# x loaded a second time as rows of tokens, its squares summed on ScalarE

**Trace summary.** How to read it: one execution, slowest core, us unless ns; L and a number is a source line. 1 busy time by engine, 2 the same in 40 slices (tenths; PEclk the granted TensorE clock), 3 DMA queues, 4 the chain that set the end, 5 groups by cost and what they waited for, 6 DMA issues and landing times.

```text
span 377.0 us, 6385 instructions; the slowest of 8 cores (375.5 to 377.0 us)
## 1 busy us (share of the span) xinstructions
PE 367.2 (97%) x2526; PEld 342.0 (91%) x2526; DVE 265.0 (70%) x403; ACT 215.0 (57%) x348; POOL 40.0 (11%) x52
## 2 busy tenths in 40 slices
PE   6999999999999999999999999999999999999994
PEld 5888888898999999999999999999999998888883
DVE  2694569658776687555699999998888888345421
ACT  3862795786545545444577667666656665434312
POOL 0002104201321240100232000000000000000001
PEclk9999999999999999999999999999999999999999
DMA  6999433343866515665464556665545554555302
GB/s 175 316 300 273 150 111 111 120 160 124 250 163 189 167 60 165 198 199 169 168 193 143 169 170 218 206 193 195 193 170 181 190 190 167 174 206 176 116 0 111
DMA packets 19326, 65.29 MB, mean 173 GB/s; under 512 B 2272, under 2 KB 3424, under 8 KB 19168
## 3 DMA queue, kind: packets, MB, share of 16 engines
q1 hardware_dynamic: 19152, 64.87, 54.6%
q10 hardware_dynamic: 144, 0.01, 0.0%
HBM read 63.82 MB, written 1.05 MB: 172 GB/s over the span
## 4 chain that ended last, share of the span: by engine, by line
PE 81%; ACT 6%; DVE 6%; issue 3%; DMA 2%; POOL 1%; SPq 0%; POOLq 0%; ACTq 0%; DVEq 0%
PE ps L743 77%; DVE w_lo L447 2%; ACT scratch L307 2%; PE ps L791 2%; DMA w_raw<-weights 2%; ACT w_hi L301 2%; ACT squares L311 1%; DVE operand_c L476 1%; PE ps L792 1%; POOL normed L702 1%; DVE scratch L469 1%; ACT operand_c L313 1%; PE ps L918 0%; POOL r_v L696 0%; DVE ws_split L643 0%
## 5 line engine op out<-in xcount | busy, mean ns | idle before, releaser
L447 DVE TENSOR_TENSOR w_lo<-w_raw,w_hi 128x1024 fp32r<-128x1024 f32 x112 | 138.8, 1241 | 73.4 <-ACT w_hi L301 72.9
L301 ACT ACTIVATE w_hi<-w_raw 128x1024 fp32r<-128x1024 f32 x112 | 118.0, 1055 | 95.0 <-PE ps L743 90.9
L743 PE MATMUL ps<-operand_a,w_hi 128*128 128x258 f32 x768 | 138.4, 282 | 0.0
L743 PEld LDWEIGHTS ps<-operand_a,w_hi 128*128 128x128 f32 x768 | 119.0, 189 | 0.0
L743 PE MATMUL ps<-operand_a,w_lo 128*128 128x258 f32 x384 | 108.8, 283 | 0.0
L743 PE MATMUL ps<-operand_b,w_hi 128*128 128x258 f32 x448 | 82.2, 284 | 0.0
L743 PEld LDWEIGHTS ps<-operand_a,w_lo 128*128 128x128 f32 x384 | 72.4, 189 | 0.0
L743 PEld LDWEIGHTS ps<-operand_b,w_hi 128*128 128x128 f32 x448 | 69.3, 189 | 0.1
L743 PE MATMUL ps<-operand_b,w_lo 128*128 128x258 f32 x224 | 63.2, 282 | 0.0
L743 PE MATMUL ps<-w_hi,operand_a 128*128 128x512 f32 x186 | 58.9, 395 | 2.0 <-DVE w_lo L557 2.0
L743 PE MATMUL ps<-w_hi,operand_c 128*128 128x512 f32 x176 | 55.6, 395 | 0.0
(11 more groups left out here) (88 smaller groups left out, 296.6 us busy)
## 6 DMA issues: line engine op xcount, KB each, us to landing
w_raw<-weights SPq DMA_DIRECT2D x112, 512.0 KB, 3.6
x<-x_t SPq DMA_DIRECT2D x8, 192.0 KB, 7.8
w_raw<-weights SPq DMA_DIRECT2D x4, 256.0 KB, 6.8
row<-v_bias SPq DMA_DIRECT2D x1, 1024.0 KB, 10.2
out<-scratch SPq DMA_DIRECT2D x4, 256.0 KB, 2.2
b_s<-gate_bias SPq DMA_DIRECT2D x1, 520.0 KB, 13.2
row<-out_gain SPq DMA_DIRECT2D x1, 512.0 KB, 7.5
ws<-gate_w SPq DMA_DIRECT2D x1, 256.0 KB, 10.6
```

The lines of the kernel that those rows point to most:

```text
L301: nc.scalar.activation(w_hi[:, p % SPLIT, :], w_raw[:, p % RAW, :], ACT.Copy).then_inc(w_hi_ready, 1)
L447: nc.vector.tensor_tensor(w_lo[:, p % SPLIT, :], w_raw[:, p % RAW, :], w_hi[:, p % SPLIT, :].bitcast(f32), ALU.subtract).then_inc(w_ready, 1)
L743: mm = nc.tensor.matmul(out_ap, left[l], right[r], start=first and n == 0, stop=last and n == 2)
```

**Starting point.**

| | before |
|---|---|
| time, median of 3 runs | 379.06 us (379.01 to 395.25) |
| profiled execution: its time, its span | 378.73 us, 377.0 us |
| spans of the eight cores | 375.5 to 377.0 us |
| TensorE, matmuls busy | 367.2 us, 97% of the span |
| VectorE busy | 265.0 us, 70% |
| ScalarE busy | 215.0 us, 57% |
| GpSimd busy | 40.0 us, 11% |
| HBM read | 63.82 MB |
| chain that ended last, TensorE's share | 81% |

**Task.**

```python
def rms_norm(x, g):
    return x * lax.rsqrt(jnp.mean(x * x, axis=-1, keepdims=True) + EPS) * g

h = rms_norm(x, a_norm_g)
u, v = jnp.split(gelu(h @ w_in + b_in), 2, axis=-1)           # 2 x 2048 columns
v = rms_norm(v, v_norm_g)
v = einsum('gts,bcsgd->bctgd', tril(w_s), chunks_of_128(v)) + b_s
x = x + (u * v) @ w_out
h = rms_norm(x, ffn_norm_g)
g, v = jnp.split(causal_conv3(h @ w_up) + conv_b, 2, axis=-1) # 2 x 2816 columns
x = x + (silu(g) * v) @ w_down
return rms_norm(x, final_norm_g)
```

**Change tried.** x is given to the program a second time, as three tiles of 128 tokens by 1024 features, and loaded behind panels 5, 6 and 7 of the weights into the place of the squares. ScalarE squares each tile and sums along its rows in the same instruction, the first behind its split of panel 7, the other two behind that of panel 8. The eight squares of transposed tiles, VectorE's four additions of squares, and the call of TensorE's sum over the partitions (three matmuls in the program, six in the trace) are gone. VectorE takes the mean of the sums right away, in its pass for panel 5; the spreading product stays behind TensorE's seventh panel.

```diff
--- before.py
+++ after.py
@@ -20,7 +20,7 @@
 PANEL = 1024
 
 
-def program(nc, x_t, weights, params, gate_bias, gate_w, v_bias, out_gain, out):
+def program(nc, x_t, x_rows, weights, params, gate_bias, gate_w, v_bias, out_gain, out):
     f32 = mybir.dt.float32
     f32r = mybir.dt.float32r
     ACT = mybir.ActivationFunctionType
@@ -58,7 +58,7 @@
     RAW, SPLIT = 4, 4
     HALVED = 2
     WARM_UP = 11
-    SUM_AFTER = 5
+    SPREAD_AFTER = 6
     MIX_LAG = 4
     LATE_MIX = 2
     EARLY = 12
@@ -96,7 +96,7 @@
 
         U_RING = 6
         scratch = sb("scratch", [P, max(KT * CH * P, CH * COLS + U_RING * WIDE)])
-        x_sq = scratch[:, 0:KT * CH * P].rearrange("p (k n) -> p k n", k=KT)
+        x_tok = scratch[:, 0:CH * D].rearrange("p (c n) -> p c n", c=CH)
         v_tiles = scratch[:, 0:2 * CH * COLS].rearrange("p (i c n) -> p i c n", i=2, c=CH)
         V_HOME = (0, 1, 1, 0)
         u = scratch[:, CH * COLS:CH * COLS + U_RING * WIDE].rearrange("p (i n) -> p i n", i=U_RING)
@@ -131,6 +131,7 @@
         diag = sb("diag", [P, WIDE])
         r_wide = sb("r_wide", [P, 2, WIDE])
         minus_half = sb("minus_half", [P, CH])
+        ss_x = sb("ss_x", [P, CH])
         ss_v = sb("ss_v", [P, GROUPS, CH])
         ss_pair = sb("ss_pair", [P, 2, CH])
         ss_sum = sb("ss_sum", [P, CH])
@@ -155,7 +156,7 @@
         Z_BANKS = O_BANKS[:6]
         D_BANKS = (O_BANKS[6:], O_BANKS[2:4])
 
-        SUM_BANKS, NORM_BANKS = (6, O_BANKS[6]), (7, O_BANKS[7])
+        SUM_BANK, NORM_BANKS = O_BANKS[6], (7, O_BANKS[7])
 
         def v_bank(f, c):
             return V_BANKS[f][c]
@@ -193,8 +194,8 @@
         ws_masked = sem("ws_masked")
         xg_hi_ready = sem("xg_hi_ready")
         xg_ready = sem("xg_ready")
+        x_tok_loaded = [sem(f"x_tok_loaded{c}") for c in range(CH)]
         x_squared = sem("x_squared")
-        x_summed = sem("x_summed")
         sums_done = sem("sums_done")
         mean_ready = sem("mean_ready")
         root_ready = sem("root_ready")
@@ -248,6 +249,7 @@
         V_TILES = GROUPS * CH
         DRAIN_BEFORE = {7: (0, 1), 8: (2, 3), 9: (4, 5), 12: (8,), 16: (11,)}
         DRAIN_AFTER = {11: (6, 7), 15: (9, 10)}
+        SQUARES = {3: (0,), 4: (1, 2)}
         BIAS = {7: (0, 1, 2), 8: (3, 4, 5), 11: (6, 7, 8), 15: (9, 10, 11)}
         V_LO = {8: (0, 1), 9: (2, 3), 10: (4, 5), 12: (6, 7), 13: (8,), 16: (9, 10), 17: (11,)}
         H_STEPS = {8: (0,), 9: (1,), 10: (2, 3), 11: (4,), 12: (5,), 13: (6,), 14: (7,)}
@@ -275,6 +277,9 @@
 
                 if p == RAW - 1:
                     sp.dma_start(par[:, 2 * KT:], params[:, 2 * KT:]).then_inc(par_loaded, 16)
+                if 0 <= p - RAW - 1 < CH:
+                    c = p - RAW - 1
+                    sp.dma_start(x_tok[:, c, :], x_rows[c]).then_inc(x_tok_loaded[c], 16)
                 if p == 2 * RAW:
                     sp.dma_start(b_v[:, :], v_bias.partition_broadcast(P)).then_inc(b_v_loaded, 16)
                 if p == 2 * RAW + 1:
@@ -326,8 +331,10 @@
                 act.wait_ge(x_loaded[k], 16)
                 nc.scalar.activation(xg[:, 0, k, :], x[:, k, :], ACT.Copy, scale=g_mix[:, k:k + 1]).then_inc(xg_hi_ready, 1)
 
-            def square_x(k):
-                nc.scalar.activation(x_sq[:, k, :], x[:, k, :], ACT.Square).then_inc(x_squared, 1)
+            def square_x(c):
+                act.wait_ge(x_tok_loaded[c], 16)
+                nc.scalar.activation(x_tok[:, c, :], x_tok[:, c, :], ACT.Square,
+                                     accum_out=ss_x[:, c:c + 1]).then_inc(x_squared, 1)
 
             act.dma_start(par[:, 0:2 * KT], params[:, 0:2 * KT]).then_inc(gains_loaded, 16)
 
@@ -346,7 +353,6 @@
                                          ACT.Copy).then_inc(w_hi_ready, 1)
                 else:
                     split(k)
-                square_x(k)
 
             for p in range(PANELS):
 
@@ -363,12 +369,13 @@
 
                 if SPLIT <= p + SPLIT < KT:
                     x_hi(p + SPLIT)
-                    square_x(p + SPLIT)
 
                 for n in DRAIN_BEFORE.get(p, ()):
                     v_drain(*divmod(n, CH))
                 if p + SPLIT < PANELS:
                     split(p + SPLIT)
+                for c in SQUARES.get(p, ()):
+                    square_x(c)
                 for n in DRAIN_AFTER.get(p, ()):
                     v_drain(*divmod(n, CH))
 
@@ -531,14 +538,6 @@
                     nc.vector.scalar_tensor_tensor(out=into, in0=src[:, tap:tap + TOKENS], scalar=conv_w[:, tap, j:j + 1],
                                                    in1=into, op0=ALU.mult, op1=ALU.add).then_inc(tapped, 1)
 
-            def add_squares(q):
-
-                dve.wait_ge(x_squared, 2 * q + 2)
-                if q > 1:
-                    dve.wait_ge(x_summed, q - 1)
-                nc.vector.tensor_tensor(x_sq[:, 0:2, :], x_sq[:, 0:2, :], x_sq[:, 2 * q:2 * q + 2, :],
-                                        ALU.add).then_inc(x_summed, 1)
-
             def x_lo(k):
                 dve.wait_ge(xg_hi_ready, k + 1)
                 nc.vector.scalar_tensor_tensor(out=xg[:, 1, k, :], in0=x[:, k, :], scalar=g_mix[:, k:k + 1],
@@ -574,8 +573,8 @@
                         gated_lo(i)
 
                 if p == Z0:
-                    dve.wait_ge(sums_done, 2)
-                    mean_of(mean_x2[:, :], ps[:, SUM_BANKS[1], 0:CH], D)
+                    dve.wait_ge(sums_done, 1)
+                    mean_of(mean_x2[:, :], ps[:, SUM_BANK, 0:CH], D)
                     dve.wait_ge(root_ready, 3)
                     spread(r_x2, X2_PARTS)
                 if p == Z0 + 1:
@@ -592,15 +591,14 @@
 
                 if SPLIT <= p + SPLIT < KT:
                     x_lo(p + SPLIT)
-                if p == SUM_AFTER:
-                    dve.wait_ge(sums_done, 1)
-                    mean_of(mean_x[:, :], ps[:, SUM_BANKS[0], 0:CH], D)
-                if p == SUM_AFTER + 1:
+                if p == SPLIT + 1:
+                    dve.wait_ge(x_squared, CH)
+                    mean_of(mean_x[:, :], ss_x[:, :], D)
                     dve.wait_ge(ident_made, 2)
                     dve.wait_ge(root_ready, 1)
                     spread(r_x, WS_PARTS)
                     dve.wait_ge(b_v_loaded, 16)
-                if p == SUM_AFTER + 2:
+                if p == SPREAD_AFTER + 1:
                     dve.wait_ge(norm_spread, 1)
                     nc.vector.tensor_copy(r_wide[:, 0, :], ps[:, NORM_BANKS[0], 0:WIDE]).then_inc(r_wide_ready, 1)
 
@@ -616,11 +614,6 @@
                     gated_lo(AT - MIX_LAG - 3)
                 if p + SPLIT < PANELS:
                     split(p + SPLIT)
-                if p in (0, 2, 3):
-                    add_squares((0, 2, 3).index(p) + 1)
-                if p == SPLIT - 1:
-                    dve.wait_ge(x_summed, Q - 1)
-                    nc.vector.tensor_tensor(x_sq[:, 0, :], x_sq[:, 0, :], x_sq[:, 1, :], ALU.add).then_inc(x_summed, 1)
                 for n in V_LO.get(p, ()):
                     v_lo(*divmod(n, CH))
 
@@ -800,8 +793,8 @@
 
             def v_step(p, f, k, t):
                 for c in range(CH):
-                    if k == 0 and f == 2:
-                        pe.wait_ge(*((mean_ready, 1), (r_wide_ready, 1), (v_biased, 1))[c])
+                    if k == 0 and f == 2 and c:
+                        pe.wait_ge(*((r_wide_ready, 1), (v_biased, 1))[c - 1])
                     if k == 0 and f == 3:
                         pe.wait_ge(v_biased, c + 2)
                     mm = product(ps[:, v_bank(f, c), :], parts(xg, k, slice(c * P, (c + 1) * P)),
@@ -834,10 +827,7 @@
                     pe.wait_ge(xg_ready, k + 1)
                     mm = v_step(k, f, k, f)
                 mm.then_inc(w_used, 1)
-                if k == SUM_AFTER:
-                    pe.wait_ge(x_summed, Q)
-                    sum_squares(SUM_BANKS[0], x_sq[:, 0, :], range(0, CH * P, P))
-                if k == SUM_AFTER + 1:
+                if k == SPREAD_AFTER:
                     pe.wait_ge(diag_ready, CH)
                     spread_norm(NORM_BANKS[0])
 
@@ -898,7 +888,7 @@
                 if j == 0:
                     pe.wait_ge(x2_summed, KT - 1)
                     pe.wait_ge(x2_done, KT)
-                    sum_squares(SUM_BANKS[1], x2_sq[:, 0, :], X2_WINDOWS)
+                    sum_squares(SUM_BANK, x2_sq[:, 0, :], X2_WINDOWS)
                 if j == 1:
                     pe.wait_ge(diag_ready, 2 * CH)
                     spread_norm(NORM_BANKS[1])
@@ -990,7 +980,7 @@
         past = np.full((P, 1), 1.0 if core else 0.0, np.float32)
         maps.append({
             "x_t": np.ascontiguousarray(rows.T.reshape(kt, P, tokens + P).transpose(1, 0, 2)),
-            "weights": weights,
+            "x_rows": np.ascontiguousarray(rows.reshape(-1, P, d)), "weights": weights,
             "params": np.ascontiguousarray(np.concatenate(small + [past], axis=1)),
             "gate_bias": gate_bias, "gate_w": gate_w, "v_bias": v_bias,
```

**Estimate beforehand.** TensorE was taken to bound the kernel in the first 40 us. Removed products gave -0.7 us and a wait for the diagonals +1.9, about +1 us on 379.06: forecast 380.0 us, range 378.0 to 382.0.

**After the run.** Slower: a run takes 0.76% more time than it did.

The changed kernel takes 382.22 us (median of 5 executions) where the kernel before takes 379.06 us; the ratio is 1.0076, 95% interval 1.0053 to 1.0099. It is 0.8% slower. In two of the five executions of each kernel some cores ran at a lower clock (394 to 395 us); the ratio here and those of the experiments leave such executions out, the medians don't. The profiled execution took 382.06 us with spans of 377.4 to 380.3 us by core, against 375.5 to 377.0 us before.

What follows compares the result with a forecast made beforehand.

Steps and rivals of the forecast that it cites:

- The gain of the six products: On TensorE from 32.54 us: the sum's six products leave its queue, so the next panel starts earlier, about 0.7 us gained.
- The four additions of squares: VectorE and ScalarE have idle time early on: fewer additions gain nothing, three wide squares cost about what eight small ones did.
- Panel 8 of the weights lands some 4 us late: In the full transfer queue: 1.57 MB more delays panel 8 about 4 us, ScalarE taking it at about 32.8, not 28.66.
- The diagonals of the norm: Behind TensorE's seventh panel: diagonals ready at about 38.6 us, wanted at 36.7, so TensorE waits about 1.9 us.
- Nothing behind gives that back: After TensorE's wait for diagonals: no later work recovers the 1.9 us, so the sum is -0.7 + 1.9, about +1 us.
- the unlikely case: Queue also delays panels 9 to 11 and bias rows; TensorE waits some 8 us, 387 us; slower by over 2%: 0.03.

**Why the prediction was half right.**

The main cause, stated outright: three transfers of 512 KB stand in a full queue ahead of weight panels that are wanted soon. With those transfers left out the kernel took 378.77 us against 379.25 before and 382.22 with them, and with the same bytes fetched in the feed-forward stage it took 378.94 us.

The forecast was 380.0 us with a range of 378.0 to 382.0, as -0.7 us for work taken off TensorE and +1.9 us for one new wait (which adds up to 380.3).

- **The gain of the six products that TensorE no longer does, 0.7 us.** It fits. Without the transfers the median is 0.5 us under the kernel before, and the mean span of the cores 0.6 us; the interval of the ratio (0.9969 to 1.0006) only just holds no change at all.
- **The four additions of squares that VectorE loses, and ScalarE's three wide squares in place of eight small ones, are worth nothing.** The same run bears it out: they are changed there too.
- **Panel 8 of the weights lands some 4 us late, and ScalarE splits it at about 32.8 us.** It was split at 32.94 us on core 1, 28.66 before. On the eight cores the split came 2.4 to 5.0 us later than before, at 30.3 to 33.0 us. The prediction had the queue move faster than its mean of 295 GB/s; it moved 323 GB/s there, by which the added 1.57 MB would take 4.9 us. That the added transfers delay what is issued behind them agrees with the Trainium skill, DMA: Bandwidth & Descriptors, section "Queues, rings and completion order", by which each DMA engine takes the descriptors of a ring in their order; the bias row, issued behind them, took 14.5 us to land, 10.2 before.
- **The diagonals of the norm are ready at 38.6 us, TensorE wants them at 36.7, a wait of 1.9 us.** TensorE was done at 36.44 us on core 1 and went on with them at 38.08, a wait of 1.64. But the cores differ: 0.3 to 1.8 us on six of them, none on the other two, 0.8 on average.
- **"Nothing behind gives that back. The sum is -0.7 + 1.9."** This step failed. The sum took panel 8 to be the only late panel that counts and left panels 9 to 11 to the unlikely case. Panel 10 had landed only some 2.4 us before its split on core 1, and came 4 us later. ScalarE and VectorE, in order, held their first work on v behind the late panels, and that chain has no slack up to the mixing weights, where TensorE's wait grew from 0.5 to 1.1 us on average. On the two cores where the work on v was no more than 0.2 us late, counted from TensorE's product with the diagonals, that wait stayed at 0.4 to 0.5 us. When the norm was moved ahead of panel 8, every wait for diagonals was gone and the kernel took 383.53 us, no less than with the change as it is. So the mechanism was the right one, the full queue, but the wait that I put into the sum is one of several that can stand in for each other. All waits of this kind together did grow by 1.9 us on average (0.43 without the transfers, 2.33 with them). That this is the very number in the sum is luck: the diagonals are 0.8 of it.
- **Left out altogether: the clock.** Behind the longer waits TensorE ran at half clock for about 3.4 us on four of eight cores, which is 1.7 us of its work, and these four were the slowest, 379.8 to 380.3 us against 377.4 to 378.1. They had waited only 0.5 us more than the others. The metric is the slowest core, so what hits some cores counts in full, and 1.7 us is most of the 2.2 us between 380.0 and 382.22. No run takes the fall away and keeps the waits, so this share is read from the trace and not from an experiment.

The measured median lies 0.2 us above the range's upper end of 382.0; the ratio times 379.06 gives 381.9. With both orders moved, the norm ahead of panel 8 and VectorE's part of panel 10 behind the first tiles of v, the kernel still took 381.02 us, where I had expected 378.8 to 379.5. There ScalarE still waited for the transfers of panels 9 and 10, on one core 4.49 and 0.87 us. How the rest divides between panel 9 on VectorE and panel 10 on ScalarE stays open.

**What to carry to other kernels.**

Before bytes are added to a queue that is near 1.00 of its engines, list for each transfer behind them when it lands and when it is wanted, and not only for the first: here the panel that had landed 2.4 us before it was wanted mattered as much as the one that was already waited for (TensorE's waits behind it grew by 1.0 us on average, the wait behind the other by 0.8). An engine that works in order passes a late transfer on to work that has nothing to do with it. The same bytes were free where 0.59 of the queue's engines were busy. And where the slowest core counts, read waits and clock of all cores: the core that waited longest for the diagonals, 1.8 us, was the shortest of all (377.4 us), and the slowest were the four where the clock fell as well.

**What the runs showed of the hardware.**

TensorE's clock fell to one half after waits that were short. On core 1 of the changed kernel three waits for the mixing weights, of 0.54, 0.62 and 0.21 us within 2.2 us, stood ahead of the fall. With VectorE's part of one late panel moved behind its first work on v, the clock fell near the end of a single wait of 2.38 us, at 36.7 to 39.1 us. The same three waits on core 3 of the changed kernel (1.4 us in all) were followed by no fall, and neither was the single wait of 1.8 us for the diagonals on core 5. So the same waits don't always bring it. It was seen more often where the waits were longer: between 30 and 110 us it hit none of 24 cores where TensorE waits 0.4 to 0.5 us on average for norm and mixing weights (the kernel before, the one without the added transfers, the one with them in the feed-forward stage), four of eight with the change (2.3 us) and three of eight with the norm ahead of panel 8 (2.7 us). These are single executions. A fall there lasted about 3.4 us; from 92 to 96 us TensorE did 18 matmuls on core 1, which had it, and 33 on core 4, which hadn't. The Trainium skill, TensorE: Matmul & The Clock Gate, section "What's actually happening", tells of a gate that sets the clock by how busy TensorE has been of late; the granted clock of 0.50 from 94 to 96 us on core 1 of the changed kernel, and of 1.00 from 88 to 92 us and from 97 to 98 us, agree with that.
